# Identity products moved from behind the routing to the waits inside it, in a two-group hybrid encoder layer with routed experts

## The chip, the cores and the metric
The kernel runs on one core of one Trainium2 chip. The metric is the device time in microseconds, the median of several executions. One execution was also taken by the hardware profiler; all rows below are of that one.

## What is computed
One trunk layer over 512 prompt tokens and 32 sample tokens, width 1024, all in fp32: modulated norm, a combined projection, two mixers (a gated recurrence and a forgetting attention), an output projection; then modulated norm and a mixture of 16 experts in 4 groups, of which each token takes one group and two experts in it. The change lies in the routing of that mixture:

```python
probs = jax.nn.softmax((t @ w_router).astype(jnp.float32), axis=-1)
sel = (probs + b_router.astype(jnp.float32)).reshape(-1, N_GROUPS, EXPERTS_PER_GROUP)
group_score = jnp.sum(lax.top_k(sel, TOP_K)[0], axis=-1)
g_idx = jnp.argmax(group_score, axis=-1)
...
e_idx = g_idx[:, None] * EXPERTS_PER_GROUP + e_local
w = jnp.take_along_axis(probs, e_idx, axis=-1)
w = w / jnp.sum(w, axis=-1, keepdims=True)
...
for e in range(N_EXPERTS):
    he = jax.nn.silu(t @ w_gate[e]) * (t @ w_up[e])
    y = y + gates[:, e:e + 1] * (he @ w_down[e]).astype(jnp.float32)
```

## The kernel before
Each engine has its program, written out by hand, and semaphores join them. A PSUM group (a product or a few that fill one bank) has a name: `begin(name)` waits until the bank's former content is read, `end(name, ins)` signals that it is filled, `filled` and `taken` wait on these two.

**Up to the routing.** TensorE projects the mixers' output for four tiles of 128 tokens and one of 32, transposes the new residual (`turn_x2`), and multiplies it with the router's weights (`router`, L2023). VectorE makes the logits of the last tile and then runs `route`.

**The routing chain.** `route` on VectorE takes the softmax (one exponential on ScalarE), the ranks in the groups, and the mask of chosen experts (`s_mk`), builds the last normed rows (`last_h2`, L1566 and L1567), and meets TensorE three times:
- "pos" (L2071, L2073; waits for the mask): running counts of the tokens of each expert. VectorE turns them into places in a list of 32-row expert tiles, each expert beginning a tile of its own.
- "tab" (L2080; waits for the one-hot rows, `s_oh`, L1201): the list of tokens for each tile. VectorE writes the gather and scatter indices (L1215 to L1221), and GpSimd starts the first two row gathers (L853).
- "gates" (L2089; waits for the weighted one-hots, `s_tg`, behind L1238): the gate of each row. VectorE copies them out (L1659), after it has ordered and transposed the first tile's rows (L1615, L1619).

**The experts.** There are 44 tiles of 32 rows on these inputs. For each, TensorE does gate and up (`gate_up`, L2104, 64 records) and the down product of the tile before (`down`, L2115, 32 records). ScalarE and VectorE do the activation between; GpSimd gathers rows two tiles ahead and scatters results. At the end the scattered rows are loaded again, added, normed and stored.

**The weights.** An expert's weights are six pieces of 1 MB (two each of gate, up, down), in four buffers of six pieces. SyncE's queue issues them (`load_piece`, L556), each when the piece four earlier has landed. The first pieces are issued during the routing, in a written order; those of expert 3's gate and up wait for both first gathers to land (L621), since they overwrite what the gathers read behind. From the fifth expert on, a buffer is taken when the gate/up products of the expert four before are done (L635).

**The identity's products.** `keep_busy(b, times)` (L1759) multiplies the 128x128 identity by itself into bank b, `times` times; nothing reads the result. Each product leaves two matmul records in the trace. It is used at several places; the one that the change removes stands behind "gates" and ahead of the first `gate_up`.

Of the kernel before, what the change touches and what calls it, by code (L numbers as in the profile page):

```python
# [61 lines left out]
def build(nc, a, out):  # L62
    ctx = ExitStack()
    with ctx:  # L64
# [233 lines left out]
        def taken(eng, name):  # L298

            who, n = rank[name]  # L300
            eng.wait_ge(read_out[who], n)
# [128 lines left out]
        def loaded(eng, name):  # L430
            s, value, _, _ = loads[name]
            eng.wait_ge(s_w[s], value)

        def wslot(name, width):
            s, _, n, _ = loads[name]
            return view(W, s * SLOT, n * SLOT // width, width)
# [128 lines left out]
        def _(sp):  # L565
# [5 lines left out]
            for name, _, _ in ring:  # L571
                s, value, n, owners = loads[name]
                if name == "wo0":
                    taken(sp, "S3")
                    load_x(sp)
                    sp.wait_ge(s_sout, 32)
                for o in dict.fromkeys(owners):
                    if o is not None:
                        filled(sp, lastuse[o])
                if name.startswith("ada"):  # L580
                    r, k = int(name[3]), int(name[5])
                    sp.dma_start(wslot(name, SLOT)[:, 0, :], w_ada[:, k, r * SLOT:(r + 1) * SLOT]).then_inc(s_w[s], 16)
                elif name.startswith("wo"):
                    k = int(name[2])
                    sp.dma_start(wslot(name, D), w_out[:, 2 * k:2 * k + 2, :]).then_inc(s_w[s], 16)
                else:
                    if name == "fv":
                        filled(sp, "Db0")
                    if name == "fq":
                        filled(sp, "Db2")  # L590
                    sp.dma_start(wslot(name, HW), w_in[:, :, cols[name]:cols[name] + HW]).then_inc(s_w[s], 16)
# [1147 lines left out]
        def _(pe):  # L1739
# [3 lines left out]
            def begin(name):  # L1743

                if before[name]:
                    taken(pe, before[name])

            def end(name, ins):
                assert where[name] == len(issued), (name, len(issued), plan[len(issued)])
                issued.append(name)  # L1750
                ins.then_inc(pe_done, 1)
# [4 lines left out]
            def keep_busy(b, times):  # L1756

                for _ in range(times):
                    T.matmul(bank[b][:, 0:P], ident[:, :], ident[:, :], start=True, stop=True)  # L1759
# [256 lines left out]
            def router(m, c):  # L2016
                i = FFN[m]
                n = ROWS[i]
                if c == 0:
                    begin(f"lg{i}")  # L2020
                taken(pe, f"r{i}{c}")
                for k in range(4 * c, 4 * c + 4):
                    ins = T.matmul(bank[3 - m % 2][0:n, 0:NE], x2T[m % 2][:, k, 0:n], wrt2[:, i // 4, k, :],  # L2023
                                   start=(k == 0), stop=(k == KT - 1))
                if c == 1:
                    end(f"lg{i}", ins)
# [36 lines left out]
            turn_x2(4, 1)  # L2063
            router(4, 1)

            begin("pos")
            pe.wait_ge(s_mk, 1)
            pe.wait_ge(s_rc, 1)
# [5 lines left out]
            end("pos", ins)  # L2074


            begin("tab")
            pe.wait_ge(s_oh, 1)
            for j in range(2 * NTILE):
# [2 lines left out]
            end("tab", ins)  # L2082


            begin("gates")
            pe.wait_ge(s_tg, 1)
            for gi, blocks in enumerate(((0, 1, 2, 3, 5, 6, 7, 8), (4, 9))):
# [1 line left out]
                    ins = T.matmul(bank[GATES][0:ET, gi * (MAXT + 2):(gi + 1) * (MAXT + 2)], row_weight[:, j, :], tile_hot[:, j, :],  # L2089
                                   start=(j == blocks[0]), stop=(j == blocks[-1]))  # L2090
            end("gates", ins)
            keep_busy(7, 12)
            pe.wait_ge(s_rd, 1)
            taken(pe, "tab")
            pe.sem_inc(s_yd, 1)
# [93 lines left out]
```

## Time and profile before

| | us |
|---|---|
| median of 3 runs | 755.72 |
| lowest, highest | 755.04, 760.47 |
| profiled execution, its own time | 753.68 |
| its span, first to last instruction | 751.9 |
| TensorE matmul busy | 670.5 (89%) |
| VectorE busy | 374.6 (50%) |

Busy times overlap and matmuls are pipelined, so 89% doesn't mean that TensorE is at its peak. The mean granted clock of TensorE over the span is 0.961 of full.

### The profile page before, as it was taken

How to read it: one execution, taken by the hardware profiler on the slowest of the kernel's cores; microseconds unless marked ns; L12 is line 12 of the kernel's file. 1: busy time of each engine (PE TensorE's matmuls, PEld its weight loads, DVE VectorE, ACT ScalarE, POOL GpSimd, SP SyncE). 2: the span in 40 equal slices, each digit the busy share in tenths (PEclk: the TensorE clock that was granted, in tenths of full speed). 3: DMA queues.
4: the chain of work that ended last, by engine and by line, in shares of the span. 5: the costliest groups of instructions: out<-in, count | busy, mean ns of one | idle time of the engine just before them, and what ended most of it. 6: DMA issues, size and time to landing. Idle time of an engine off the chain costs nothing. (4 is left out here: it accounts for less than half of the span.)

```text
span 751.9 us, 19197 instructions
## 1 busy us (share of the span) xinstructions
PE 670.5 (89%) x7511; PEld 440.4 (59%) x7511; DVE 374.6 (50%) x1054; ACT 209.7 (28%) x427; POOL 207.4 (28%) x339
## 2 busy tenths in 40 slices
PE   2999999999859999998999992699999999999981
PEld 1686467544536667665855552566666666676740
DVE  4200003449776732466645348455555555555556
ACT  4220016540451201366301110123232322323213
POOL 1111220275502010310100000244344534444422
PEclk9999999999997999999899995699999999999997
DMA  8983565603003323560195219699999999999744
GB/s 320 405 306 112 224 236 197 243 14 113 30 29 120 142 62 134 194 235 1 32 423 208 85 71 397 259 414 414 415 414 415 417 408 411 395 419 413 261 171 176
DMA packets 38417, 182.95 MB, mean 243 GB/s; under 512 B 5912, under 2 KB 6312, under 8 KB 22672
## 3 DMA queue, kind: packets, MB, share of 16 engines
q1 hardware_dynamic: 29968, 158.88, 53.4%
q0 software_dynamic: 8384, 23.12, 8.5%
q8 instruction: 51, 0.84, 0.4%
q14 instruction: 14, 0.11, 0.0%
HBM read 169.57 MB, written 15.28 MB: 246 GB/s over the span
## 5 line engine op out<-in xcount | busy, mean ns | idle before, releaser
L1809 PE MATMUL bank<-weights,x_hT 128*128 128x512 f32 x256 | 111.3, 593 | 0.0
L1793 PE MATMUL bank<-x_hT,weights 128*128 128x272 f32 x384 | 89.5, 394 | 0.0
L2104 PE MATMUL bank<-weights,R 128*32 128x256 f32 x1408 | 80.6, 379 | 5.0 <-issue 3.8
L1809 PEld LDWEIGHTS bank<-weights,x_hT 128*128 128x128 f32 x256 | 48.1, 190 | 59.6 <-issue 59.6
L1793 PEld LDWEIGHTS bank<-x_hT,weights 128*128 128x128 f32 x384 | 72.4, 190 | 16.8 <-issue 1.9
L859 POOL DMA_INDIRECT y_d<-R,x_hT x44 | 45.4, 1032 | 96.7 <-DVE R L1615 46.0
L2104 PEld LDWEIGHTS bank<-weights,R 128*32 128x32 f32 x1408 | 53.8, 110 | 28.6 <-issue 7.0
L1109 ACT ACT_TABLE_LOAD x44 | 56.5, 1283 | 21.0 <-DVEq L1225 20.3
L1109 ACT ACTIVATE R<-bank 128x128 f32<-128x128 f32 x44 | 12.2, 278 | 175.4 <-PE bank L2104 175.4
L853 POOL DMA_INDIRECT R<-h_d,x_hT x46 | 48.0, 1044 | 45.5 <-POOL x_hT L872 27.2
L2033 PE MATMUL bank<-weights,x_hT 128*128 128x512 f32 x128 | 56.9, 596 | 0.0
L2115 PE MATMUL bank<-R 128*32 128x256 f32 x704 | 42.6, 379 | 1.5 <-DVE R L1655 1.5
L2115 PE MATMUL bank<-weights,R 128*32 128x256 f32 x704 | 42.6, 379 | 0.0
L2104 PE MATMUL bank<-R 128*32 128x256 f32 x704 | 40.3, 379 | 1.9 <-issue 1.9
L2104 PE MATMUL bank<-x_hT,R 128*32 128x256 f32 x704 | 40.3, 379 | 1.4 <-issue 1.4
L2033 PEld LDWEIGHTS bank<-weights,x_hT 128*128 128x128 f32 x128 | 23.6, 190 | 26.4 <-issue 26.3
L1619 DVE STREAM_TRANSPOSE R<-R 128x256 f32<-128x256 f32 x45 | 20.1, 446 | 37.8 <-PE bank L2104 37.8
L2104 PEld LDWEIGHTS bank<-R 128*32 128x32 f32 x704 | 27.2, 110 | 13.6 <-issue 3.7
L1773 PE MATMUL bank<-weights,cpad 128*32 128x512 f32 x192 | 24.2, 630 | 11.9 <-DMA weights<-in_w_ada 11.9
L2104 PEld LDWEIGHTS bank<-x_hT,R 128*32 128x32 f32 x704 | 27.3, 110 | 12.7 <-issue 2.7
L2115 PEld LDWEIGHTS bank<-R 128*32 128x32 f32 x704 | 27.6, 110 | 12.2 <-issue 2.0
L2115 PEld LDWEIGHTS bank<-weights,R 128*32 128x32 f32 x704 | 27.7, 110 | 10.3
(358 smaller groups left out, 969.9 us busy)
## 6 DMA issues: line engine op xcount, KB each, us to landing
weights<-in_w_ada SPq DMA_DIRECT2D x24, 1024.0 KB, 11.2
weights<-in_w_exp_gate SPq DMA_DIRECT2D x16, 1024.0 KB, 10.8
weights<-in_w_exp_down SPq DMA_DIRECT2D x16, 1024.0 KB, 11.4
weights<-in_w_exp_up SPq DMA_DIRECT2D x16, 1024.0 KB, 10.9
R<-in_w_exp_down SPq DMA_DIRECT2D x16, 1024.0 KB
weights<-in_w_in SPq DMA_DIRECT2D x7, 2048.0 KB, 9.2
R<-in_w_exp_up SPq DMA_DIRECT2D x8, 1024.0 KB, 11.0
R<-in_w_exp_gate SPq DMA_DIRECT2D x8, 1024.0 KB, 11.1
```

Of the source, the lines that this page charges most:

```text
L853: pool.indirect_dma_start(xg[:, par * QD:(par + 1) * QD], None, h2_quarters, bass.IndirectOffsetOnAxis(ap=rows, axis=0), bounds_check=last ...
L859: pool.indirect_dma_start(y_quarters, bass.IndirectOffsetOnAxis(ap=scatter_rows[par], axis=0), ysb[:, par * QD:(par + 1) * QD], None, boun ...
L1109: A.activation(hs, bank[2][:, 0:P], ACT.Silu).then_inc(s_sil, 1)
L1619: V.transpose(XT.rearrange("p b r -> p (b r)"), xsort.rearrange("p b r -> p (b r)")).then_inc(s_xt, 1)
L1773: ins = T.matmul(bank[b][32 * j:32 * j + 32, :], cpad[:, k, :], w[:, j * 512:(j + 1) * 512], start=(k == 0), stop=(k == KT - 1))
L1793: ins = T.matmul(bank[b][:, 0:HALF], w[:, k, h * P:(h + 1) * P], hT[:, k, c * HALF:(c + 1) * HALF], start=(n == 0), stop=(n == KT - 1))
L1809: ins = T.matmul(bank[b][:, :], hT[:, k, i * P:(i + 1) * P], w[:, k, :], start=(k == 0), stop=(k == KT - 1))
L2033: ins = T.matmul(b[:, :], hT[:, k, i * P:(i + 1) * P], wslot(f"wo{k // 2}", D)[:, k % 2, c * 512:(c + 1) * 512], start=(k == 0), stop=(k = ...
L2104: ins = T.matmul(bank[2][32 * j:32 * j + 32, 0:2 * P].rearrange("p (w f) -> p w f", w=2), XT[:, k, :], W2[:, :, k, j * P:(j + 1) * P], sta ...
L2115: ins = T.matmul(bank[6][32 * j:32 * j + 32, 0:QD], heT[:, f, :], Wd[:, f, j * QD:(j + 1) * QD], start=(f == 0), stop=(f == FT - 1))
```

## The change
Twelve identity products leave the place behind "gates". Twenty are put ahead of the wait for "pos", twelve ahead of the wait for "tab" and fourteen ahead of the wait for "gates". They use the same bank as before. Nothing else is changed.

```diff
             router(4, 0)
             turn_x2(4, 1)
             router(4, 1)
 
+            keep_busy(7, 20)
             begin("pos")
             pe.wait_ge(s_mk, 1)
             pe.wait_ge(s_rc, 1)
...
             end("pos", ins)
 
 
+            keep_busy(7, 12)
             begin("tab")
             pe.wait_ge(s_oh, 1)
...
             end("tab", ins)
 
 
+            keep_busy(7, 14)
             begin("gates")
             pe.wait_ge(s_tg, 1)
...
             end("gates", ins)
-            keep_busy(7, 12)
             pe.wait_ge(s_rd, 1)
             taken(pe, "tab")
             pe.sem_inc(s_yd, 1)
```

## Rows read from the trace of the kernel before

**Rows 1.** The page's 40 slices of 18.8 us: granted clock and DMA share, tenths.

```profile
PEclk9999999999997999999899995699999999999997
DMA  8983565603003323560195219699999999999744
```

**Rows 2.** Order of time, TensorE: start us, us, operation, count, [idle before <-releaser].

```profile
452.08 1.07 PE L2023 MATMUL bank<-cpad,weights 128*128 128x16 f32 x8 [1.00 <-ACT weights L1092]
461.02 0.71 PE L2071 MATMUL bank<-R 128*128 128x96 f32 x2 [7.88 <-issue]
461.53 2.21 PE L2073 MATMUL bank<-R 128*128 128x80 f32 x10
469.17 2.38 PE L2080 MATMUL bank<-R 128*32 128x66 f32 x20 [5.44 <-DVE R L1201]
477.19 2.38 PE L2089 MATMUL bank<-R 128*32 128x66 f32 x20 [5.64 <-DVE R L1238]
479.50 3.85 PE L1759 MATMUL bank<-ident 128*128 128x128 f32 x24
483.28 3.66 PE L2104 MATMUL bank<-weights,R 128*32 128x256 f32 x64
488.08 3.66 PE L2104 MATMUL bank<-weights,R 128*32 128x256 f32 x64 [1.14 <-DVE R L1633]
```

**Rows 3.** Order of time, all engines, 463 to 479 us.

```profile
463.85 0.17 DVE L1177 TENSOR_SCALAR R<-bank 128x16 int32<-128x16 f32 x1 [0.34 <-PE bank L2073]
...
471.66 0.21 DVE L1215 TENSOR_SCALAR R<-bank 32x66 f32<-32x66 f32 x1 [1.53 <-PE bank L2080]
...
473.85 1.13 POOL L853 DMA_INDIRECT R<-h_d,x_hT  x1 [9.52 <-DVE x_hT L1218]
...
476.55 0.49 DVE L1238 TENSOR_TENSOR R<-R 128x320 f32<-128x320 f32 x1
...
478.02 0.45 DVE L1619 STREAM_TRANSPOSE R<-R 128x256 f32<-128x256 f32 x1
...
478.09 0.33 SPq L556 DMA_DIRECT2D x_hT<-in_w_exp_up  x1
```

**Rows 4.** Waits of SyncE's queue, 440 us on: total us, times, longest us.

```profile
SPq L621 <- DMA R<-h_d,x_hT: 13.5, 2, 12.4
...
SPq L635 <- PE bank L2104: 4.3, 1, 4.3
```

**Rows 5.** SyncE's order of time, and its line L556, 676 to 692 us.

```profile
682.79 2.82 SPq L556 DMA_DIRECT2D x_hT<-in_w_exp_up  x2
...
DMA to landing us min/median/max: 11.4/11.4/11.4
```

**Rows 6.** Order of time, TensorE, 690 to 745 us.

```profile
700.13 3.66 PE L2104 MATMUL bank<-x_hT,R 128*32 128x256 f32 x64
...
722.61 1.93 PE L2115 MATMUL bank<-R 128*32 128x256 f32 x32 [1.55 <-DVE R L1655]
...
735.31 1.98 PE L2157 MATMUL bank<-weights,ident 128*128 128x512 f32 x4 [0.55 <-DMA weights<-y_d]
```

**Rows 7.** Windows: busy us of PE, PEld, DVE, ACT, POOL; clock, DMA share, GB/s.

```profile
454.00:454.50 0.50, 0.00 (x0) 0.00 (x0) 0.25 (x2) 0.19 (x1) 0.00 (x0) 0.62 1.27 344
481.00:481.50 0.50, 0.50 (x4) 0.50 (x4) 0.00 (x0) 0.00 (x0) 0.45 (x1) 0.57 0.98 410
740.50:741.00 0.50, 0.00 (x0) 0.00 (x0) 0.43 (x5) 0.00 (x0) 0.00 (x0) 0.84 0.00 0
```

**Rows 8.** Order of time, TensorE: identity products elsewhere, at full and half clock.

```profile
34.88 2.40 PE L1759 MATMUL bank<-ident 128*128 128x128 f32 x20
...
367.53 1.06 PE L1759 MATMUL bank<-ident 128*128 128x128 f32 x4
368.38 0.80 PE L1782 MATMUL bank<-ident,R 128*128 128x128 f32 x4
```

**Rows 9.** Line L1567, VectorE: duration ns min/median/max, first and last start.

```profile
L1567 DVE TENSOR_TENSOR R<-R x5: 1211/1225/1226, 396.2 to 462.3; 128x1024 f32<-128x1024 f32 x4, 32x1024 f32<-32x1024 f32 x1
```

## The prediction

> **What bounds the kernel now.** I read the page's slices first [rows 1]. From the 27th slice (489 us on) to the 37th the granted clock is whole and the DMA engines are busy in nine tenths or more. In the 25th and 26th (451 to 489 us) the clock is well under full, lower than anywhere else, and in the 26th the DMA share falls to 6 tenths. So the routing chain is a stretch in which both resources that carry the experts stand partly idle, and the experts behind it use both nearly fully. The change acts there.
>
> TensorE's order of time [rows 2] gives the chain. Router's last products start at 452.08. Then it waits 7.88 us for "pos" (461.02), 5.44 for "tab" (469.17), 5.64 for "gates" (477.19). The identity's 24 records (12 products of two records each) follow at 479.50 with no wait, and the first gate/up product starts at 483.28, again with no wait ahead of it. From there TensorE is hardly idle: the first wait is 1.14 us at the second tile.
>
> The mixed order of time [rows 3] shows who runs the chain: VectorE. It waited for TensorE at two places only, 0.34 us at the end of "pos" and 1.53 us at the end of "tab". Behind "tab" come the gather (473.85), the weights of the gates (last step 476.55, 0.49 long), the first tile's transpose (478.02, 0.45 long, so rows are ready at 478.47) and, at 478.09, SyncE's next weight transfer. That transfer waited 13.5 us for the gathers to land [rows 4]: the DMA engines' pause ends with "tab", not with "gates".
>
> Last, how much lead the weights have. Of the last expert, the second up-piece is issued at 682.79 + 2.82 - 0.33 = 685.28 and lands 11.4 us later, at 696.7 [rows 5]; its first gate/up product starts at 700.13 [rows 6]. The margin is 3.4 us, the smallest of all: the same working for experts 4 to 14 gives 6.6 us or more. SyncE waits for TensorE only once, 4.3 us at 488 to 492 [rows 4], with transfers outstanding and the DMA engines busy; otherwise it waits for landings. The weight stream is therefore at its own rate from 478.09 on, and a faster TensorE doesn't quicken it. That is the ceiling of this change.
>
> **The change part by part.** *Removed: 12 products behind "gates".* They hold TensorE from 479.50 to 483.28, 3.78 us [rows 2]. Everything that the first tile needs was there at 478.47 [rows 3]; weights of expert 0 were loaded long before; so the stall ends at "gates". What is late next is that VectorE copies the gates out before it serves tile 0; its four copies take 1.2 us and end before the first gate/up product is done. Nothing else stood behind these products but the first tile.
>
> What the products gave back was clock. The granted clock rose at 481.4 (the half microsecond 481.0 to 481.5 has 0.57) [rows 7], in an unbroken run that began at 477.19. Were it to rise at the same moment without them, the first tile (3.66 us at full clock, 3.45 from start to start) would begin at 479.50, do half speed until 481.43, 0.97 us' worth, and end after 2.5 more, at 484.1 with its tail instead of 486.9: a gain of 2.8, not 3.8.
>
> *Added: 20, 12 and 14 products.* One product costs 0.85 / 2 = 0.43 us at half clock (two products from 367.53 to 368.38) and some 0.22 at full (ten in 2.40 with a tail) [rows 8].
> - Ahead of "pos": 20 x 0.22 = 4.4, from 453.1 to 457.5 of a wait until 461.02. At half clock it would be 8.6, to 461.7, and 0.7 us late. The clock is whole when they begin (it fell at 454.1, behind sparse products), so I take 0.
> - Ahead of "tab": from 463.6. At half clock 5.2, to 468.8, 0.4 before it is wanted. Cost 0 in either case.
> - Ahead of "gates": from 471.45. At half clock 6.0, to 477.4, 0.3 late; at full clock 3.1, to 474.5. I take 0.
> No DMA and no other queue is passed; the products write a bank whose last reader (the projection y30) is done before the router's last input exists. VectorE beside dense products runs no slower: its 1024-wide row operation took 1211 to 1226 ns in all five places, beside projections and beside "pos" [rows 9].
>
> *What the clock does for the routing products.* At "pos" I expect no gain: 3.5 us of idleness lie ahead of it, and the clock fell at 740.8 after the last product had ended at 735.31 + 1.98 = 737.3, as long a pause [rows 6, 7]. But "pos" and the 12 products behind it now make one run from 461.02 of 2.6 us and up to 5.2 more; the run that raised the clock at 481.4 was 4.2 long. So it should be whole by some 465.3, and these products end near 467. Then comes an idle 2 to 3 us until 469.17. Rows on both sides: with 1.55 us idle before the last down product [rows 6] the clock stayed whole, after 3.5 it had fallen. Before, "tab" took 2.38 for 20 records, some 0.115 each from start to start, at half clock; the shape has no row at full clock. The bounds of the gain are 0 (clock down, or the issue of records sets the pace) and half of 2.3, 1.15; a gate/up record of 256 columns takes only 3.45 / 64 = 0.054 from start to start, so no floor of issue stands in the way. I take 1.15; VectorE had 1.53 us of waiting to give up, so all of it reaches the chain. The gathers, the gates' weights, the first transpose and the restart of the weight stream all move 1.15 earlier. Below nothing the bound is the 0.7 of the overrun ahead of "pos".
>
> "gates" at full clock: another 0 to 1.15. It would start at 476.05 and end at 477.25, the first tile's rows being ready at 477.3; the first gate/up product starts at 477.4, up to 5.9 us earlier than now. If instead the clock falls in the partly idle stretch before "gates", a run of 4.2 us at half speed costs 2.1: TensorE's own gain lies between 3.8 and 5.9.
>
> **Sum.** TensorE could be 3.8 to 5.9 us earlier; the last expert's weights allow 3.4 + 1.15 = 4.55. The smaller counts: 3.8 to 4.55, and I take 4.4. Everything behind the last expert (scatter, reload, final norm) follows the last tile and moves with it. Against the profiled execution's own 753.68 (span 751.9 and 1.8 around it) that gives 749.3. The median of the runs shown is 755.72, 2.0 above it; the same 4.4 off gives 751.3. A measurement of this kernel can tell some 1% (7.6 us) from no change, so this counts as within 1%.
>
> **The rivals.**
> *The clock isn't kept.* The filler warms nothing that matters: the clock is down again at 469.17 and at 477.19. For it: the three pauses lose only part of their length, 3.5, 2 to 3 and up to 2.7 us stay idle, and a pause of 3.5 with denser work before it had dropped the clock [rows 7]. Against it: 1.55 did not. Then the weight stream is where it was, the ceiling is 3.4, and TensorE gains 2.8 by the working above (3.4 at most if "gates" alone is fast): some 3.1, 752.6. The Trainium skill, in TensorE: Matmul & The Clock Gate, Part 4, says that a transpose against the identity does not count as TensorE's business and that the full clock does not come with it. If it held for the identity times the identity, this rival would be the outcome with certainty. The clock did rise at 481.4 in the middle of such products [rows 2, 7], so I leave the rival at the chance that the pauses give it.
>
> *The weights set the end.* The margin of 3.4 comes from one execution; landings may be later when gathers and scatters of earlier tiles crowd the same engines, and TensorE then waits for the last expert instead. For it: the DMA share is at its limit all the way [rows 1], and the wait on release of 4.3 us [rows 4] shows that stream and tiles are coupled. Against it: nothing moves more bytes. It leaves 0 to 2 us of gain: 754.7.
>
> *Slower: VectorE yields to TensorE.* VectorE runs the chain, and some 11 us of its steps (4.4 + 3.6 + 3) now lie beside identity products that read the same memory. The chain grows by 11 us times the slowdown; at 40% the 4.4 are used up, and beyond it the kernel is slower; at 60%, 2.2 us slower, 757.9. Against it stands the row operation that took 1.21 to 1.23 us in every company [rows 9].
>
> *More than forecast.* If "pos" too is fast, VectorE gets back 0.34 [rows 3], and if the margin of the last expert is wider than read, TensorE's whole 5.9 count: up to 6.2 off, 749.5.
>
> **How the numbers follow.** Forecast 751.3: 0.50. Clock not kept, 752.6: 0.31. Weights set the end, 754.7: 0.09. More than forecast, 749.5: 0.06. Slower, 757.9: 0.04. The range must reach 754.7 above with a little for the median's own scatter (755.04 to 755.72 for two of three runs), and 749.5 below with as much: 748.0 to 755.7. Faster by over 1% needs less than 748.2: 0.06, from the last of the gains with a lucky median. Slower by over 1% needs 763.3: 0.02. Within 1%: 0.92.
>
> **What would show it.** Right: no identity records between "gates" and the first gate/up product; 40 records ahead of "pos", 24 ahead of "tab", 28 ahead of "gates", each ended before its routing product is due; granted clock whole at "tab", whose 20 records then span about 1.3 us, not 2.38; VectorE's wait there near 0.4; SyncE's restart near 477; first gate/up near 477.4 to 479; and a wait of TensorE for weights of the last expert, up to 1.4 us, that wasn't there before. Wrong: a clock at half through "tab" or the first tile, a later "pos", longer VectorE steps, or an unchanged restart of the weight stream. A last expert that never waits, with the whole gain arriving, would say that the ceiling was misread.

## The result and the profile after

The changed kernel takes 754.32 us in the median of 19 executions (751.83 to 756.9). The kernel before takes 757.24 over as many (the three that stood ahead of the prediction had a median of 755.72). The ratio is 0.9962, with an interval of 0.9949 to 0.9975: 2.9 us faster (1.9 to 3.9). The forecast was 4.4 faster. Sign and kind were right; the forecast gain was half as much again as the measured one. Of the 3.0 us between the forecast time, 751.3, and the measured 754.32, 1.5 lie in the start: the forecast set out from 755.72, and over 19 executions the kernel before takes 757.24. One execution of e8 below took 2941.55 us at a mean granted clock of 0.225 and is left out of the comparison.

The profiled execution of the changed kernel took 755.9 us, its span is 754.1, longer than the 751.9 before. That is no contradiction. The router's last products start at 457.08 in it and at 452.08 before [rows 2], 5.0 us later, and nothing ahead of them was changed: executions differ there (over the fourteen profiles of this study that start lies between 452.1 and 457.8). So below every time is also given as counted from the router's last products. From there to the end it is 299.8 us before and 297.0 after: 2.8 less, close to the 2.9 of the medians.

TensorE's order of time, after (start us, us, operation, count, idle before):

```profile
457.08 1.06 PE L2023 MATMUL bank<-cpad,weights 128*128 128x16 f32 x8 [1.00 <-ACT weights L1092]
457.99 4.71 PE L1759 MATMUL bank<-ident 128*128 128x128 f32 x40
466.01 0.58 PE L2072 MATMUL bank<-R 128*128 128x96 f32 x2 [3.31 <-issue]
466.39 2.21 PE L2074 MATMUL bank<-R 128*128 128x80 f32 x10
468.44 5.09 PE L1759 MATMUL bank<-ident 128*128 128x128 f32 x24
473.96 1.32 PE L2082 MATMUL bank<-R 128*32 128x66 f32 x20 [0.43 <-DVE R L1201]
475.21 3.39 PE L1759 MATMUL bank<-ident 128*128 128x128 f32 x28
480.88 1.32 PE L2092 MATMUL bank<-R 128*32 128x66 f32 x20 [2.28 <-DVE R L1238]
483.10 5.35 PE L2106 MATMUL bank<-weights,R 128*32 128x256 f32 x64 [0.91 <-DVE R L1619]
489.58 3.66 PE L2106 MATMUL bank<-weights,R 128*32 128x256 f32 x64 [1.13 <-DVE R L1633]
```

Set beside [rows 2]: the identity's records stand inside the three waits and each group ends before its routing product is due. "tab" and "gates" take 1.32 us where they took 2.38. The first gate/up product starts 26.0 us after the router's last products; before it was 31.2, so 5.2 earlier. But it takes 5.35 us and not 3.66, and the second tile is only 3.5 earlier (32.5 against 36.0).

The clock, in windows of half a microsecond (the third number from the end):

```profile
464.50:465.00 0.50, 0.00 (x0) 0.00 (x0) 0.43 (x3) 0.00 (x0) 0.00 (x0) 1.00 0.99 328
471.50:472.00 0.50, 0.50 (x5) 0.50 (x4) 0.43 (x3) 0.00 (x0) 0.00 (x0) 0.50 0.98 410
481.50:482.00 0.50, 0.50 (x12) 0.50 (x10) 0.47 (x2) 0.00 (x0) 0.18 (x1) 1.00 0.08 29
485.00:485.50 0.50, 0.50 (x8) 0.27 (x4) 0.00 (x0) 0.00 (x0) 0.50 (x1) 0.50 1.12 475
```

It is whole just ahead of "pos" and half during the products behind it; it is whole again for "tab", the 14 products and "gates"; then it is half once more under the first tile, which is the 1.7 us that this tile lost. What came before that fall was 2.28 us of rest, ended by "gates", and 0.91 of rest behind it.

The chain at "tab" and behind it, in the order of time of all engines:

```profile
475.39 0.21 DVE L1215 TENSOR_SCALAR R<-bank 32x66 f32<-32x66 f32 x1 [0.47 <-PE bank L2082]
...
478.04 1.13 POOL L853 DMA_INDIRECT R<-h_d,x_hT  x1 [8.72 <-issue]
...
481.71 0.45 DVE L1619 STREAM_TRANSPOSE R<-R 128x256 f32<-128x256 f32 x1
...
482.26 0.33 SPq L556 DMA_DIRECT2D x_hT<-in_w_exp_up  x1
```

VectorE's wait for "tab" fell from 1.53 to 0.47. Counted from the router, VectorE is 1.27 us earlier there (18.31 against 19.58), the first transpose 1.31 earlier, but the gather and SyncE's restart of the weight stream only 0.8 (20.96 against 21.77, 25.18 against 26.01). The gather has another releaser now: the line of GpSimd's store of the normed rows, issued at 468.78, says

```profile
  POOL R L853: 8.7, 1
...
DMA to landing us min/median/max: 8.2/8.2/8.2
```

so it lands at 477.0, after the indices are ready (the last of the gather's four index steps ends at 476.67). Before, that wait was hidden behind the slower "tab".

Behind "gates" stands 0.91 us of rest, put down to the transpose, though that ended at 482.16 and the tile started at 483.10. TensorE's sequencer was loading registers, the tile count and the base of the first expert (start times in us after the durations):

```profile
L2123 PEldq TENSOR_LOAD <-x_hT x1: 490/490/490, 481.2 to 481.2; - x1
L2124 PEldq TENSOR_LOAD <-x_hT x1: 313/313/313, 482.0 to 482.0; - x1
L2124 PEldq SEQ_ASSERT  x1: 18/18/18, 482.6 to 482.6; - x1
```

1.4 us of work. In the kernel before it lay under the twelve identity products (481.1 to 482.6), in e1 below under "gates" at half clock (480.1 to 481.5, "gates" until 482.08). It stands bare only where these products are gone and "gates" is short too.

The last expert, after:

```profile
692.51 3.49 SPq L556 DMA_DIRECT2D R<-in_w_exp_down  x2
...
DMA to landing us min/median/max: 11.3/11.3/11.3
```

```profile
702.48 3.66 PE L2106 MATMUL bank<-x_hT,R 128*32 128x256 f32 x64
...
707.66 3.66 PE L2106 MATMUL bank<-x_hT,R 128*32 128x256 f32 x64
...
724.96 1.93 PE L2117 MATMUL bank<-R 128*32 128x256 f32 x32 [1.55 <-DVE R L1655]
```

The last down piece is issued at 692.51 + 3.49 - 0.33 = 695.67 and lands at 707.0; the last expert's second tile starts at 707.66. The program waits for that piece ahead of this tile, and 0.7 us are left, of which some 0.5 passes between a landing and the start that it releases (e4 below). No wait for weights shows, but hardly anything is left.

### The profile page after: what moved, and what is told of

The parts are those of the page before. It is cut to its first block and busy times, and to the rows that moved or that the text cites. A ratio compares the mean times of both kernels' runs of the same rounds, so it can differ in the third digit from the quotient of the medians.

```text
span 754.1 us, 19333 instructions
## 1 busy us (share of the span) xinstructions
PE 684.2 (91%) x7579; PEld 450.8 (60%) x7579; DVE 374.0 (50%) x1054; ACT 210.0 (28%) x427; POOL 207.9 (28%) x339
## 5 line engine op out<-in xcount | busy, mean ns | idle before, releaser
L1809 PE MATMUL bank<-weights,x_hT 128*128 128x512 f32 x256 | 113.0, 601 | 0.0
L2106 PE MATMUL bank<-weights,R 128*32 128x256 f32 x1408 | 82.3, 385 | 5.7 <-issue 3.7
L2033 PE MATMUL bank<-weights,x_hT 128*128 128x512 f32 x128 | 58.6, 611 | 0.0
L2117 PE MATMUL bank<-weights,R 128*32 128x256 f32 x704 | 42.6, 379 | 0.0
L2033 PEld LDWEIGHTS bank<-weights,x_hT 128*128 128x128 f32 x128 | 24.2, 195 | 27.5 <-issue 27.4
```

The source lines that it names most:

```text
L1809: ins = T.matmul(bank[b][:, :], hT[:, k, i * P:(i + 1) * P], w[:, k, :], start=(k == 0), stop=(k == KT - 1))
L2033: ins = T.matmul(b[:, :], hT[:, k, i * P:(i + 1) * P], wslot(f"wo{k // 2}", D)[:, k % 2, c * 512:(c + 1) * 512], start=(k == 0), stop=(k = ...
L2106: ins = T.matmul(bank[2][32 * j:32 * j + 32, 0:2 * P].rearrange("p (w f) -> p w f", w=2), XT[:, k, :], W2[:, :, k, j * P:(j + 1) * P], sta ...
L2117: ins = T.matmul(bank[6][32 * j:32 * j + 32, 0:QD], heT[:, f, :], Wd[:, f, j * QD:(j + 1) * QD], start=(f == 0), stop=(f == FT - 1))
```

## The experiments

All were compared with the kernel before on the same chip. The times in the columns are us after the router's last products, from each profile; "last down" is the start of the last down product.

| kernel | ratio, interval | tab | gates | first tile | second tile | last down |
|---|---|---|---|---|---|---|
| before | 1 | 17.1, 2.38 long | 25.1, 2.38 | 31.2 | 36.0 | 270.5 |
| changed | 0.9962 (0.9949 to 0.9975) | 16.9, 1.32 | 23.8, 1.32 | 26.0 | 32.5 | 267.9 |
| e1 removal only | 0.9978 (0.9956 to 1.0000) | 17.1, 2.38 | 25.1, 2.38 | 27.5 | 33.2 | 268.6 |
| e2 products only | 0.9968 (0.9948 to 0.9988) | 16.9, 1.32 | 23.9, 1.31 | 28.0 | 32.8 | 268.0 |
| e3 early loads | 0.9946 (0.9928 to 0.9964) | 17.2, 2.38 | 25.1, 1.32 | 26.6 | 31.4 | 268.1 |
| e4 32, 22, 22 | 0.9964 (0.9943 to 0.9985) | 16.6, 1.32 | 23.5, 1.31 | 25.8 | 30.6 | 267.4 |
| e5 store first | 0.9964 (0.9942 to 0.9985) | 16.6, 2.38 | 24.6, 1.31 | 26.9 | 31.7 | 268.4 |
| e6 e4, late wait | 0.9944 (0.9924 to 0.9964) | 16.6, 1.32 | 23.5, 1.31 | 25.8 | 30.6 | 266.9 |
| e7 all four | 0.9975 (0.9956 to 0.9993) | 16.6, 1.32 | 23.6, 1.32 | 27.5 | 32.3 | 268.7 |
| e8 only 14 | 0.9950 (0.9934 to 0.9965) | 17.1, 2.38 | 25.1, 1.31 | 27.4 | 32.1 | 268.5 |
| e9 e6, early loads | 0.9973 (0.9956 to 0.9991) | 16.6, 1.32 | 23.6, 1.31 | 24.9 | 29.7 | 266.7 |
| e10 before, late wait | 1.0005 (0.9994 to 1.0017) | 17.1, 2.38 | 25.1, 2.38 | 31.1 | 35.9 | 271.1 |
| e11 changed, late wait | 0.9948 (0.9932 to 0.9965) | 17.0, 1.32 | 23.9, 1.31 | 26.2 | 32.6 | 267.4 |
| e12 e11, early loads | 0.9953 (0.9932 to 0.9975) | 16.6, 1.32 | 23.6, 1.32 | 24.9 | 29.7 | 269.1 |

The table already shows the answer to the main question: kernels whose second tile is 2.8 to 6.3 us earlier start their last down product 1.5 to 3.9 us earlier. The lead is made ahead of the experts and cut along them, much of it at the last one. The medians are coarser than the profiles: apart from e10, every interval in the table overlaps that of the change, so what sets the variants apart is read from single executions. e9's is the fastest of its 12, those of e3 and e12 are the slowest of their 11 and 8.

**e1, removal only.**

```diff
             end("gates", ins)
-            keep_busy(7, 12)
             pe.wait_ge(s_rd, 1)
```

> Only the twelve products behind gates are taken out, none are added. Theory (the gain is mostly the removed stall, less what the clock costs the first tile): gates end as late as in the kernel before, the first gate/up product starts 2.8 to 3.8 us earlier and the first tile ends 2 to 2.8 us earlier because it runs at half clock until the clock rises; the median falls by 1.7 to 2.8 us. Rival (the fillers carry the gain by keeping the clock whole, the removal alone only trades product time against half clock in the first tile): under 1 us.

Measured: 1.7 us faster (0 to 3.3).

```profile
479.70 2.38 PE L2089 MATMUL bank<-R 128*32 128x66 f32 x20 [5.64 <-DVE R L1238]
482.11 4.54 PE L2103 MATMUL bank<-weights,R 128*32 128x256 f32 x64
487.78 3.66 PE L2103 MATMUL bank<-weights,R 128*32 128x256 f32 x64 [1.14 <-DVE R L1633]
```

The first tile starts 3.7 us earlier, takes 0.9 longer, and the second is 2.8 earlier: the working of the prediction for this part, to the tenth. Not all of it reaches the end (1.9 at the last down product). Ahead of the last expert's second tile stands a rest:

```profile
705.90 3.66 PE L2103 MATMUL bank<-x_hT,R 128*32 128x256 f32 x64 [0.29 <-issue]
```

TensorE's sequencer passed the wait for that expert's last down piece at 705.5, 0.4 us ahead of this start. SyncE's restart lies where it was (26.0 us after the router's last products), so this is the limit of the weight stream with no shift of the stream: 1.9 us.

**e2, products only.** As the change, with `keep_busy(7, 12)` left behind "gates".

> The 20, 12 and 14 products are added and the twelve behind gates stay. Theory: tab is 1.1 us shorter, gates start 1.3 us earlier and are another 1.1 shorter; the products behind gates hold TensorE 2.8 us at full clock and up to 4.6 if the clock has fallen; the first tile ends 1.5 to 3.4 us earlier relative to the router's last products, the median falls by 0.8 to 2.5. Rival (the fillers are worth nothing where only TensorE's start counts): under 0.5 us.

Measured: 2.4 us faster (0.9 to 3.9).

```profile
481.71 1.31 PE L2092 MATMUL bank<-R 128*32 128x66 f32 x20 [2.32 <-DVE R L1238]
482.95 2.94 PE L1759 MATMUL bank<-ident 128*128 128x128 f32 x24
485.85 3.66 PE L2107 MATMUL bank<-weights,R 128*32 128x256 f32 x64
```

Here the clock did not fall under the first tile (3.66 us), the twelve products took 2.9, and the second tile is 3.2 earlier. So either half of the change alone brings about as much as both, as far as the medians can tell. The rival that products in the waits are worth nothing falls.

**e3, early loads.**

```diff
             keep_busy(7, 14)
+            pe.wait_ge(s_rd, 1)
+            here = counts(0)
             begin("gates")
...
-            pe.wait_ge(s_rd, 1)
             taken(pe, "tab")
...
-            here = counts(0)
             for e in range(NE):
```

> The changed kernel, with the two register loads of the first expert's tile count and base moved from behind gates to ahead of the wait for gates. Theory (these loads, some 1.5 us on TensorE's sequencer, were hidden under the removed products and now stand bare for 0.9 us between the first rows' transpose and the first gate/up product): that gap falls from 0.94 to 0.2 us; the median falls by 0.4 to 0.9 against the changed kernel, 3.3 to 3.9 against the one before. Rival (the gap is a delivery of VectorE's signal, not the loads): the gap stays at 0.9, the median is that of the changed kernel.

```profile
476.59 5.20 PE L1759 MATMUL bank<-ident 128*128 128x128 f32 x28
482.26 1.32 PE L2099 MATMUL bank<-R 128*32 128x66 f32 x20 [0.47 <-DVE R L1238]
483.74 3.66 PE L2112 MATMUL bank<-weights,R 128*32 128x256 f32 x64 [0.16 <-DVE R L1619]
```

The rest between transpose and tile fell from 0.91 to 0.16: the bare loads are shown. The kernel is 4.1 us faster than before (2.7 to 5.4). And for the first time the weights show as a wait, twice, at the last expert:

```profile
702.13 3.66 PE L2112 MATMUL bank<-x_hT,R 128*32 128x256 f32 x64 [0.42 <-DMA x_hT<-in_w_exp_up]
...
707.96 3.66 PE L2112 MATMUL bank<-x_hT,R 128*32 128x256 f32 x64 [0.44 <-DMA R<-in_w_exp_down]
```

**e4, more products.** 32, 22 and 22 in place of 20, 12 and 14.

> The changed kernel with 32, 22 and 22 products in place of 20, 12 and 14. Theory (the clock fell in the idle rests of the three waits, and at half clock the first tile lost 1.7 us): the clock stays whole from the router to the experts, the first tile takes 3.7 us instead of 5.35 and ends 1.7 earlier, the median falls by another 1 to 1.7 us. Rival (the clock's fall is not set by these pauses, or the products overrun their waits at half clock): pos, tab or gates start later than VectorE allows, by up to 4 us, and the median is no better or worse than that of the changed kernel.

```profile
481.81 3.66 PE L2106 MATMUL bank<-weights,R 128*32 128x256 f32 x64 [1.01 <-issue]
486.60 3.66 PE L2106 MATMUL bank<-weights,R 128*32 128x256 f32 x64 [1.13 <-DVE R L1633]
...
699.40 3.66 PE L2106 MATMUL bank<-x_hT,R 128*32 128x256 f32 x64 [0.54 <-DMA x_hT<-in_w_exp_up]
...
706.10 3.66 PE L2106 MATMUL bank<-x_hT,R 128*32 128x256 f32 x64 [1.32 <-DMA R<-in_w_exp_down]
```

The clock stayed whole from the router to the second tile, the first tile took 3.66, the second tile is 5.4 us earlier than before and 1.9 earlier than in the changed kernel, as the theory says. Yet the median gain is 2.7 (1.1 to 4.3), no more than the change's. Ahead of the last expert the lead is still 5.4; across its first two tiles it falls to 3.1. The second down piece, issued at 693.48, landed 12.1 us later, at 705.6; the tile that it released started 0.5 behind that. This is the ceiling, seen.

**e5, store first.**

```diff
             sp.wait_ge(s_h2, NTILE)
-            first_pieces(1, (5, 4))
             sp.wait_ge(s_x2w, 16 * NTILE)
             both(sp, s_h2w)
+            first_pieces(1, (5, 4))
```

> The changed kernel with the last two weight pieces issued before the gathers (down pieces of expert 1) put behind the landing of the normed rows' store, instead of just ahead of it. Theory (after the change the first gather waits no longer for tab's indices but for that store, which stands in line behind 2 MB of weights): the store lands in under 6 us instead of 8.2, the first gather starts 0.3 to 0.5 us earlier relative to the router's last products, SyncE's restart likewise. The median moves by 0 to 0.5 from that of the changed kernel, which this cannot resolve; the trace decides. Rival (the gather's start is GpSimd's own time after the indices): gather and restart stay at 21.0 and 25.2 us after the router's last products.

The store landed in 5.3 us instead of 8.2, but this profile has its clock at half for "tab" (2.38 long), so the gather came at 21.3 and says nothing. e7 has the same edit with "tab" at full clock and decides: there the first gather started at 20.2, 0.8 earlier than after the change, but its rows came later.

```profile
471.98 2.05 SPq L556 DMA_DIRECT2D weights<-in_w_exp_down  x2
...
474.47 1.13 POOL L853 DMA_INDIRECT R<-h_d,x_hT  x1 [7.95 <-DVE x_hT L1218]
```

```profile
480.87 0.39 DVE L1615 COPY R<-R 128x256 f32<-128x256 f32 x1 [3.19 <-DMA R<-h_d,x_hT]
```

The 2 MB of weights are now issued from 471.98 on, 2.5 us ahead of the gather, and VectorE waits 3.19 us for its rows; after the change, with the weights issued 9.5 us ahead of it, 0.55. In e5, with 4.0 us between, it waits 0.80. That the weights hold the gather is argued from this order and not shown by itself. The edit moves the delay from one place to another.

**e6, late wait.** As e4, and in the last expert:

```diff
+                if late:
+                    gate_up(par, base + 1)
                 for c in range(4, 6):
                     pe.wait_ge(s_we[par][c], loads_done)
                     pe.sem_inc(s_whole, 1)
+                if late:
+                    down(par, base + 1)
...
-                with pe.Fori(1, nt) as i:
+                with pe.Fori(2 if late else 1, nt) as i:
```

> The kernel with 32, 22 and 22 products, and in the last expert alone the wait for its two down pieces is moved from ahead of its second gate/up product to behind it. Theory (the weight stream is the ceiling: these pieces end the last wait, and TensorE's whole lead above 3 us is lost there): the wait of 1.3 us at the last expert's second tile goes, the last down product starts 4.2 to 4.8 us earlier than in the kernel before, the median falls by 1 to 1.6 against the 32-22-22 kernel, to 4 to 4.5 under the one before. Rival (the lead is lost to contention along all experts or in the tail): no change of the median, the last tile is no earlier.

```profile
699.25 3.66 PE L2106 MATMUL bank<-x_hT,R 128*32 128x256 f32 x64 [1.31 <-DMA x_hT<-in_w_exp_up]
...
704.43 3.66 PE L2106 MATMUL bank<-x_hT,R 128*32 128x256 f32 x64
```

The wait for the down pieces is gone, as expected, and the median gain grew from 2.7 to 4.2 us (2.7 to 5.8). The up pieces now hold the expert's first tile for 1.31, so the last down product is 3.6 earlier, not the 4.2 to 4.8 expected.

**e7, all four together.** 

> 32, 22 and 22 products, early register loads, store first, late wait for the last expert's down pieces, together. Theory: first gate/up product 6 us earlier than in the kernel before, second tile 5.8 to 6.2 earlier, the last expert then waits for its up pieces; the last down product 4.6 to 5.2 earlier, the median 4.5 to 5.2 under the kernel before. Rival (the stream's ceiling is met elsewhere, or at 3 us): 3 us under it as the changed kernel.

Measured: 1.9 us faster (0.5 to 3.3). It missed the expected 4.5 to 5.2: the late gather above puts the first tile at 27.5.

**e8, only the 14 products ahead of "gates".**

> The changed kernel without the 20 products ahead of pos and the 12 ahead of tab: only the 14 ahead of gates, and the removal. Theory: tab stays at 2.38 us, gates start as in the kernel before; 14 products take 5 to 6 us mostly at half clock, the clock rises in them, gates take 1.3, the first tile 3.7 to 4.6; the second tile is 3.8 to 4.8 us earlier, and the end is 1.8 to 3 earlier, held by the weight stream; the median within 0.7 us of the changed kernel's. Rival (the routing's own shortening by tab is what reaches the end): the median 1.2 us or more above the changed kernel's.

```profile
473.93 4.93 PE L1759 MATMUL bank<-ident 128*128 128x128 f32 x28
479.64 1.31 PE L2090 MATMUL bank<-R 128*32 128x66 f32 x20 [0.78 <-DVE R L1238]
481.87 3.66 PE L2104 MATMUL bank<-weights,R 128*32 128x256 f32 x64 [0.91 <-DVE R L1619]
```

3.8 us faster (2.6 to 5.0); the change's interval overlaps. With "tab" as slow as before, the 14 products alone raise the clock for "gates" and the first tile. That "tab" is faster in the change is not seen in the median. In the profiles it may be: the last down product is 2.0 earlier here and 2.65 in the change. This kernel's stream restarts at 26.0 like that of the kernel before, and it meets the weights:

```profile
656.58 3.66 PE L2104 MATMUL bank<-weights,R 128*32 128x256 f32 x64 [1.46 <-issue]
...
705.72 3.66 PE L2104 MATMUL bank<-x_hT,R 128*32 128x256 f32 x64 [0.42 <-DMA R<-in_w_exp_down]
```

The second line is the last expert's second tile, 2.0 us earlier than in the kernel before: the same limit as in e1. The first is the second tile of expert 12. There the sequencer passed the wait for the last down piece 1.6 us after the start of the down product ahead; in the kernel before it does so after 0.6. The register loads for the next expert come only behind that wait, so a late piece costs their time too. In the profiles of e3, e4, e5 and e12 it is 1.0 to 1.2 at the same place.

**e9, e6 with the early loads.**

> 32, 22 and 22 products, early register loads and the late wait for the last expert's down pieces; the store's place is as in the changed kernel again. Theory: the first gate/up product starts 6 us earlier than in the kernel before, with no gap of 1 us behind gates; the last expert then waits 1.5 to 2.5 us for its up pieces, so that the last down product is 3.4 to 4 us earlier, no more than with late wait alone; the median 3.5 to 4.5 under the kernel before. Rival (the stream is not what holds the end): the whole 6 us arrive.

```profile
697.10 3.66 PE L2112 MATMUL bank<-x_hT,R 128*32 128x256 f32 x64 [1.91 <-DMA x_hT<-in_w_exp_up]
```

The trace, of the fastest of the 12 executions (750.73 us), did as expected: second tile 6.3 earlier, 1.9 of wait for the up pieces, last down product 3.9 earlier. The median did not: 2.0 faster (0.7 to 3.3).

**e10, the late wait in the kernel before.**

> The kernel before, with only the late wait for the last expert's down pieces. Theory (before, the weights are ready about 1 us ahead of need, so nothing waits for them): no change, within 0.3 us apart from scatter. Rival (the moved wait is a gain of its own): 1 us or more faster.

No change, as the theory says: 0.4 us slower, and the interval reaches from 0.5 faster to 1.3 slower. The late wait is worth nothing where TensorE comes behind the weights.

**e11, the late wait in the changed kernel.**

> The changed kernel with only the late wait for the last expert's down pieces added. Theory (the change spends the margin of these pieces, and in a part of its executions they hold the last expert): 0.2 to 1 us under the changed kernel's median, 3 to 4 under the kernel before; in the profile no wait for weights ahead of the last expert's second tile. Rival (the clock alone sets what is lost): the changed kernel's median.

3.9 us faster than before (2.6 to 5.1), 1.0 more than the change; the intervals overlap, so this alone isn't shown. The profile has no wait for weights.

**e12, e11 with the early loads.**

> The changed kernel (20, 12 and 14 products) with the early register loads and the late wait for the last expert's down pieces. It tells apart why the two kernels that have 32, 22 and 22 products and the early loads gained only 2 us in the median while their profiles show more. Theory A (22 products ahead of tab overrun their wait by up to 2.8 us in executions in which the clock is at half there): this kernel, whose 12 products end in time at either clock, is 3.5 to 4.5 us faster than the kernel before. Theory B (the early loads themselves cost time, since TensorE's program then waits for the routing's end ahead of gates): it gains 2 us like those two.

3.6 us faster: at the low edge of theory A, but the interval (1.9 to 5.1) holds both theories, so it does not decide. Its profile, of the slowest of the 8 executions (757.48 us against a median of 753.17), shows a third way to lose the lead:

```profile
702.34 5.29 PE L2112 MATMUL bank<-x_hT,R 128*32 128x256 f32 x64 [2.25 <-DMA x_hT<-in_w_exp_up]
```

```profile
702.50:703.00 0.50, 0.50 (x8) 0.27 (x7) 0.46 (x2) 0.00 (x0) 0.47 (x1) 0.50 1.02 418
```

TensorE came 5.6 us early to the last expert and waited 2.25 for its up pieces. Behind that the clock was at half, and the tile took 5.29. Of a lead of 5.6, 1.5 was left. Whether this, or products that overrun their wait at half clock, is what holds back the medians of e7 and e9 stays open.

## Why the prediction was off

*The stall goes with the products behind "gates".* Right. 3.8 was removed; e1 shows 3.7 of it at the first tile's start, and 2.8 left at the second tile, the predicted figure.

*The products fit the waits and cost nothing.* Right in the profile: 4.71, 5.09 and 3.39 us, each ended in time, VectorE no slower (below).

*The clock is back for "tab" and "gates".* Right in size (1.32 against 2.38, so 1.06 each; 1.15 was taken), but partly by luck, since the way there was another. The clock was to be whole by some 465.3, which is 13.2 us after the router's last products, and the second group of products to leave 2 to 3 us of rest. It was whole when "pos" began, fell within "pos" (mean 0.67 in 466.0 to 466.5) and came back at 473.0, 15.9 after the router, 1.0 ahead of "tab"; the 12 products took 5.09 and left 0.43. In e12 it was still at half in 473.0 to 473.5, and "tab" at 474.02 took 1.32. Nor is it certain of any one execution: with the same counts the profiles of e3 and e5 have "tab" at half clock and the first tile at full, the change's and e11's have it the other way round, and e12's has both at full.

*The first tile.* Its start was put at 25.3 us after the router's last products (477.4 - 452.1) and came at 26.0. The missing 0.7 is a cost that the prediction put at nothing: the sequencer's register loads, which the removed products had covered, stand bare by 0.9, and by 0.16 when they are issued earlier (e3). So the step "everything that the first tile needs was there at 478.47" failed; the two registers were not there. That the clock could fall in the rest ahead of "gates" was named, at up to 2.1 us; it cost 1.7. 5.9 less 1.7 less 0.7 is 3.5, TensorE's own gain at the second tile. It is below the low end of "TensorE could be 3.8 to 5.9 us earlier", and 2.65 is left of it at the last down product. No wait for weights shows in this profile, so this is the failed step that set its time: the term for TensorE's own gain was too large. The 0.85 lost between is in the rests at each expert's second tile. TensorE's waits from 480 us on, after:

```profile
PE bank L2106 <- issue: 8.0, 14, 0.8
```

Before it was 7.1. In these rests the sequencer loads the next expert's registers, in 297 to 680 ns for the first of the two. That looks like scatter and no effect of the change: e10, which is the kernel before up to the last expert, has 7.8 and loses 0.6 likewise. It is not shown to be scatter.

*The ceiling: 3.4 + 1.15 = 4.55.* This step failed too, by 1.6 us, and the forecast of 4.4 stood just under it. Both terms were too large. The margin was read at the last expert's first tile, against its up pieces. But the program waits for the two down pieces ahead of that expert's second gate/up product, not ahead of its first down product. The last of them was issued at 691.24, and the second tile started at 705.31. When it landed the trace does not say; the 11.4 us of [rows 5] belong to a gate piece issued at 676.94, and the 3.4 was worked out with them as well. Taken with 11.4 it is an estimate of 702.6, which leaves 2.7 us, of which 0.5 passes between a landing and the start it releases (e4): 2.2. In the same kernel up to there, e10, this piece took 11.3. e1 and e8, whose stream is not shifted, show the limit itself at 1.9 and 2.0. The 6.6 us or more of the experts ahead were read in the same way; at expert 12's wait for its down pieces e8 met the weights 3.0 us earlier than the kernel before passes it, at 200.3 us after the router's last products against 203.3. The other term, the stream's shift, was 0.8 at the restart and not 1.15, because the gather met the store of the normed rows. 2.2 + 0.8 is 3.0. The changed kernel's 2.65 in the profile and 2.9 in the median lie just under it, e4 with 3.1 at it, and with that wait moved (e6) 3.6 came through. So the cap was the right mechanism with the wrong margin, and in the changed kernel both limits nearly coincide: TensorE's own 2.7 and the stream's 3.0. With either limit as measured, 3.5 at the second tile or 3.0 for the stream, the sum would have come near the 2.9. Which of them holds the median is not shown; e11, with the wait moved, is 1.0 faster, with overlapping intervals. That the stream keeps its own rate held: SyncE's 4.3 us of waiting for TensorE [rows 4], and 0.9 more at L638 that the prediction did not count, are gone after the change, and the last piece landed only some 0.6 earlier by the same estimate.

*The signs.* Of those named for a right forecast, the wait for the last expert's weights did not come in the changed kernel; of those for a wrong one, half clock through the first tile did.

*The rivals.* "The clock isn't kept" came half true, with "tab" fast and the first tile slow. "The weights set the end" was given 0.09 and 0 to 2 us of gain; its mechanism caps the variants that go faster, at 1.9 and 2.0 us where the stream restarts as before (e1, e8) and at 3.1 where it restarts 0.9 earlier (e4). "VectorE yields to TensorE" is refuted. The same step before, beside no product, and after, beside the first group of identity products:

```profile
455.67 0.49 DVE L1152 TENSOR_TENSOR R<-R 128x320 f32<-128x320 f32 x1
```

```profile
460.66 0.49 DVE L1152 TENSOR_TENSOR R<-R 128x320 f32<-128x320 f32 x1
```

L1201, beside the second group, took 0.84 in both, and "pos" starts 8.94 us after the router's last products before and 8.93 after. The rule of the Trainium skill that was weighed (TensorE: Matmul & The Clock Gate, Part 4: transposes against the identity do not bring the full clock) does not carry over to plain products of the identity: in e8 only "tab" and 14 such products stood ahead of "gates" in a stretch that had begun at half clock, the granted clock rose within these products (0.81 in 477.0 to 477.5) and "gates" took 1.31.

*The best version.* e6, e3 and e11 have the lowest ratios, 0.9944 to 0.9948; among them and the changed kernel the intervals overlap. None is shown to beat the change.

## What to carry to other kernels

When the start of a long loop is pulled forward, the gain is the smallest lead of its input stream over all waits that the loop's program holds, and each piece must be measured at the instruction that waits for it, not at the one that uses it. e8 lost 1 us of its lead at such a wait of expert 12, ahead of the last one. A filler that is removed may have covered work that no busy row shows, such as register loads on the sequencer: look for it among the queue's own instructions. And times of two single profiles are compared from a common event just ahead of the change, since what lies before it may differ by more than the effect.

## What was not expected

- Executions differ by up to 5 us ahead of the routing, though TensorE's program is the same there, and with other stretches at half clock. In the changed kernel's profile 6 records of the projection L2033 took 4.52 us from 386.99 on, with a mean granted clock of 0.69 over 386.5 to 389.5; in that of the kernel before 8 records took 3.68 from 383.68 on.
- One wait of 2.25 us on weights in an otherwise dense run was followed by half clock (e12); one of 1.91 was not (e9).
- VectorE waited 3.19 us for the first gather's rows where 2 MB of weights were issued 2.5 us ahead of it (e7), 0.80 with 4.0 us between (e5) and 0.55 with 9.5 (changed).
